# A new order of steps on the odd cores of a two-role encoder layer

## What was changed

Every role gets lists of its own. Even cores keep theirs. On odd cores the opening and the transition stage, which `part1` used to generate, become lists (`START`, `MID`), and `BESIDE` and `LAST` are permuted; the lists of the second pass are copied as they are. Operations, buffers and the rules for waits are the same.

```diff
+ORDERS["tail"]["START"] = """
+xb.0.0 rv.F.1 xa.0.0 xa.0.1 tp.0.0 xb.0.1 sq.F.1 sl.0.0 xs.F.1 dt.0 dq.0 tp.0.1 dp.0 xb.0.2 cu.0 ce.0 tr.F.1.0 xa.0.2
+ev.F.1.0 tp.0.2 xb.0.3 sl.0.1 ws.0.0 ev.F.1.1 sl.0.2 tr.F.1.1 xa.0.3 tp.0.3 ws.0.1 xb.0.4 xa.0.4 sl.0.3 tf.0.0 tp.0.4
+sl.0.4 ws.0.2 xb.1.0 xd.0.0 xa.1.0 hd.0 xd.0.1 hc.1 tp.1.0 bt.0 tb.0 tf.0.1 sq.F.2 rv.F.2 sl.1.0 ms.0 xb.1.1 dt.1
+xa.1.1 hu.0 xs.F.2 dq.1 tp.1.1 dp.1 xb.1.2 ws.0.3 cu.1 xa.1.2 ce.1 ev.F.2.0 tr.F.2.0 tp.1.2 sl.1.1 ws.1.0 tr.F.2.1
+ev.F.2.1 sl.1.2 tp.1.3 xa.1.3 xb.1.3 ws.1.1 xb.1.4 xa.1.4 sq.M.0 sl.1.3 ws.1.2 tp.1.4 sl.1.4 rv.M.0 tr.M.0.0 ev.M.0.0
+xs.M.0 ws.1.3 ev.M.0.1 tr.M.0.1
+""".split()
...
-BESIDE = """
-ev.F.0.0 me.-1.0 g.0.0 ge.0.0 sl.-1.4 mx.-1.1 ev.F.0.1 hc.0 tf.-1.0 xb.0.0 me.-1.1 tf.-1.1 xd.-1.0 tb.-1 xa.0.0 tp.0.0
-sl.0.0 v.0.0 xb.0.1 bt.-1 ms.-1 hd.-1 dt.0 xd.-1.1 vs.0.0 xa.0.1 sq.F.1 tp.0.1 dq.0 sl.0.1 u.0.0 xb.0.2 vn.0.0 ue.0.0
...
+ORDERS["tail"]["BESIDE"] = """
+ev.F.0.0 me.-1.0 ev.F.0.1 sl.-1.4 g.0.0 ge.0.0 mx.-1.1 tf.-1.0 me.-1.1 xb.0.0 tf.-1.1 xa.0.0 xd.-1.0 tb.-1 sl.0.0
+v.0.0 xb.0.1 ms.-1 hd.-1 xd.-1.1 bt.-1 tp.0.0 dt.0 xa.0.1 sq.F.1 vs.0.0 u.0.0 tp.0.1 dq.0 sl.0.1 ue.0.0 xb.0.2 hc.0
...
+    orders = ORDERS["tail" if nf else "head"]
...
-        part1(0)
-        part1(1)
-        for step in (("sq", "M", 0), ("rv", "M", 0), ("xs", "M", 0), ("tr", "M", 0, 0), ("ev", "M", 0, 0),
-                     ("tr", "M", 0, 1), ("ev", "M", 0, 1)):
-            add(True, *step)
+        for token in orders["START"]:
+            kind, rest = entry(token)
+            add(True, kind, *rest)
         for q in range((nf - 2) // 4):
             beside(2 + 4 * q, 3 * q)
...
-        part1(nf)
+        for token in orders["MID"]:
...
         last_of_part1(nf + 1)
```

More of the change, by code:

```diff
@@ L28 @@
 DT_BESIDE = [0, 1, 3]
-BESIDE = """
-ev.F.0.0 me.-1.0 g.0.0 ge.0.0 sl.-1.4 mx.-1.1 ev.F.0.1 hc.0 tf.-1.0 xb.0.0 me.-1.1 tf.-1.1 xd.-1.0 tb.-1 xa.0.0 tp.0.0
-sl.0.0 v.0.0 xb.0.1 bt.-1 ms.-1 hd.-1 dt.0 xd.-1.1 vs.0.0 xa.0.1 sq.F.1 tp.0.1 dq.0 sl.0.1 u.0.0 xb.0.2 vn.0.0 ue.0.0
-rv.F.1 xa.0.2 tp.0.2 g.0.1 u.0.1 ge.0.1 ue.0.1 xb.0.3 dp.0 xa.0.3 tp.0.3 xs.F.1 v.0.1 cu.0 ce.0 g.0.2 vs.0.1 sl.0.2
-ge.0.2 xb.0.4 xa.0.4 tp.0.4 tr.F.1.0 tr.F.1.1 ev.F.1.0 ev.F.1.1 sl.0.3 sq.M.1 sl.0.4 hc.1 rv.M.1 u.0.2 tf.0.0 xd.0.0
@@ L36 @@
[L36 to L45, removed]
@@ L46 @@
-ev.M.3.1 hd.2 g.2.2 ms.2 rv.F.4 ge.2.2 xb.3.3 dp.3 vn.2.1 xs.F.4 u.2.2 ue.2.2 cu.3 hu.2 xa.3.3 tp.3.3 g.2.3 ce.3 u.2.3
-ge.2.3 ue.2.3 sl.3.2 xb.3.4 mx.2.0 xa.3.4 sl.3.3 tp.3.4 tr.F.4.0 tr.F.4.1
-""".split()
-ALONE = """
+ORDERS = {"head": {}, "tail": {}}
+ORDERS["tail"]["START"] = """
+xb.0.0 rv.F.1 xa.0.0 xa.0.1 tp.0.0 xb.0.1 sq.F.1 sl.0.0 xs.F.1 dt.0 dq.0 tp.0.1 dp.0 xb.0.2 cu.0 ce.0 tr.F.1.0 xa.0.2
+ev.F.1.0 tp.0.2 xb.0.3 sl.0.1 ws.0.0 ev.F.1.1 sl.0.2 tr.F.1.1 xa.0.3 tp.0.3 ws.0.1 xb.0.4 xa.0.4 sl.0.3 tf.0.0 tp.0.4
@@ new lines @@
+v.0.0 xb.0.1 ms.-1 hd.-1 xd.-1.1 bt.-1 tp.0.0 dt.0 xa.0.1 sq.F.1 vs.0.0 u.0.0 tp.0.1 dq.0 sl.0.1 ue.0.0 xb.0.2 hc.0
+vn.0.0 rv.F.1 xa.0.2 g.0.1 tp.0.2 u.0.1 ge.0.1 ue.0.1 dp.0 xa.0.3 tp.0.3 xb.0.3 cu.0 xs.F.1 ce.0 g.0.2 vs.0.1 v.0.1
+sl.0.2 ge.0.2 xa.0.4 tp.0.4 xb.0.4 tr.F.1.0 tr.F.1.1 ev.F.1.0 ev.F.1.1 sl.0.3 sq.M.1 sl.0.4 xa.1.0 hc.1 ue.0.2 u.0.2
+xb.1.0 rv.M.1 hu.-1 tf.0.0 xd.0.0 g.0.3 ge.0.3 tr.M.1.0 xs.M.1 tp.1.0 ev.M.1.0 vn.0.1 u.0.3 ue.0.3 tf.0.1 tr.M.1.1
+xd.0.1 hd.0 xb.1.1 mx.0.0 tb.0 g.1.0 xa.1.1 ev.M.1.1 tp.1.1 dt.1 rv.F.2 me.0.0 sq.F.2 bt.0 ms.0 xb.1.2 sl.1.0 dq.1
@@ new lines @@
+xa.1.2 sl.1.1 v.1.0 tp.1.2 xb.1.3 hu.0 vs.1.0 dp.1 ge.1.0 mx.0.1 xa.1.3 tp.1.3 cu.1 ce.1 u.1.0 xs.F.2 ue.1.0 u.1.1
+xb.1.4 sl.1.2 vn.1.0 xa.1.4 g.1.1 tp.1.4 ge.1.1 hd.1 ue.1.1 me.0.1 v.1.1 sl.1.3 tr.F.2.0 tr.F.2.1 ev.F.2.0 sl.1.4
+ev.F.2.1 vs.1.1 tf.1.0 xd.1.0 hc.2 xb.2.0 xa.2.0 tp.2.0 xd.1.1 tb.1 g.1.2 bt.1 tf.1.1 sq.M.2 xb.2.1 rv.M.2 ms.1 dt.2
+ge.1.2 xa.2.1 tp.2.1 hu.1 sl.2.0 dq.2 sl.2.1 u.1.2 ue.1.2 xb.2.2 xs.M.2 xa.2.2 vn.1.1 g.1.3 ge.1.3 tp.2.2 tr.M.2.0
+ev.M.2.0 ue.1.3 u.1.3 tr.M.2.1 ev.M.2.1 dp.2 sq.F.3 rv.F.3 xs.F.3 xb.2.3 tp.2.3 mx.1.0 xa.2.3 cu.2 me.1.0 ce.2 v.2.0
@@ new lines @@
+xb.2.4 sl.2.2 sl.2.3 tp.2.4 xa.2.4 g.2.0 ge.2.0 tr.F.3.0 tr.F.3.1 ev.F.3.0 sl.2.4 ev.F.3.1 vs.2.0 mx.1.1 u.2.0 ue.2.0
+hc.3 tf.2.0 sq.M.3 xd.2.0 xb.3.0 g.2.1 u.2.1 xb.3.1 me.1.1 tf.2.1 rv.M.3 xa.3.0 xs.M.3 dt.3 ge.2.1 tb.2 tp.3.0 ue.2.1
+vn.2.0 tr.M.3.0 sl.3.0 xd.2.1 xa.3.1 dq.3 v.2.1 tp.3.1 bt.2 xb.3.2 ev.M.3.0 vs.2.1 sl.3.1 xa.3.2 tr.M.3.1 sq.F.4
+tp.3.2 ev.M.3.1 g.2.2 hd.2 ms.2 rv.F.4 ge.2.2 xb.3.3 dp.3 vn.2.1 xs.F.4 u.2.2 cu.3 ue.2.2 tp.3.3 hu.2 xa.3.3 g.2.3
+ce.3 u.2.3 ue.2.3 ge.2.3 sl.3.2 xb.3.4 mx.2.0 tr.F.4.0 sl.3.3 tp.3.4 tr.F.4.1 xa.3.4
@@ new lines @@
+""".split()
+ORDERS["tail"]["MID"] = """
+tf.-1.0 xa.0.0 xd.-1.0 hd.-1 xb.0.0 mx.-1.1 xd.-1.1 tf.-1.1 tp.0.0 ge.0.0 hc.0 bt.-1 me.-1.1 g.0.0 u.0.0 tb.-1 v.0.0
+sl.0.0 ue.0.0 vs.0.0 xa.0.1 hu.-1 vn.0.0 xb.0.1 ms.-1 dq.0 dt.0 ge.0.1 g.0.1 tp.0.1 dp.0 xb.0.2 cu.0 tp.0.2 xa.0.2
+ce.0 u.0.1 sq.M.1 sl.0.1 xa.0.3 v.0.1 rv.M.1 xb.0.3 vs.0.1 ue.0.1 g.0.2 xs.M.1 ge.0.2 tp.0.3 ev.M.1.0 tr.M.1.0 sl.0.2
+u.0.2 ue.0.2 xb.0.4 vn.0.1 sl.0.3 xa.0.4 tp.0.4 ge.0.3 g.0.3 sl.0.4 ue.0.3 u.0.3 tr.M.1.1 ev.M.1.1 me.0.0 mx.0.0
@@ L52 @@
+xb.0.5 xa.0.5 tp.0.5 sl.0.5
+""".split()
+ORDERS["head"]["ALONE"] = """
 sq.M.1 rv.M.1 xb.0.0 g.0.0 v.0.0 ge.0.0 u.0.0 mx.-1.1 xa.0.0 tp.0.0 xs.M.1 xb.0.1 g.0.1 sl.0.0 xa.0.1 vs.0.0 ue.0.0
@@ L56 @@
 """.split()
[L59 to L64, removed]
+ORDERS["head"]["LAST"] = """
+g.0.0 ge.0.0 mx.-1.1 me.-1.1 wss hl.1 hc.0 sq.M.1 rv.M.1 xs.M.1 v.0.0 vs.0.0 u.0.0 ue.0.0 vn.0.0 g.0.1 ge.0.1 dt.0
+dq.0 u.0.1 ue.0.1 tr.M.1.0 dp.0 ev.M.1.0 tr.M.1.1 v.0.1 mx.0.0 ev.M.1.1 cu.0 ce.0 dt.1 dq.1 g.0.2 ge.0.2 u.0.2 g.0.3
+u.0.3 vs.0.1 vn.0.1 ue.0.2 ge.0.3 ue.0.3 v.1.0 dp.1 me.0.0 vs.1.0 cu.1 xb.0.0 xa.0.0 tp.0.0 ce.1 g.1.0 ge.1.0 u.1.0
+xb.0.1 ue.1.0 vn.1.0 z.0.0 g.1.1 z.0.1 ze.0.0 u.1.1 ge.1.1 mx.0.1 g.1.2 ue.1.1 me.0.1 u.1.2 g.1.3 ze.0.1 u.1.3 sl.0.0
+mx.1.0 ge.1.2 xa.0.1 ue.1.2 ge.1.3 tp.0.1 xb.0.2 xa.0.2 sl.0.1 z.0.2 ze.0.2 ue.1.3 me.1.0 tp.0.2 sl.0.2 z.0.3 ze.0.3
 """.split()
-HALF0 = """
-hd tp.0 sc.0 xb.0 lx xa.0 sl.0 tb bt o.0 tx o.1 sc.1 em.0 mc xb.1 xa.1 tp.1 hc cb o.2 sc.2 sg.0 ew.0 sls mz shd o.3 sg.1
-ew.1 zs ms hu tp.2 xb.2 xa.2 em.1 z.0 oe ye.0 ym.0 ze.0 gg m2 z.1 ze.1 ye.1 ym.1 sl.1 sl.2 gl
+ORDERS["head"]["HALF0"] = """
+hd tp.0 sc.0 xb.0 lx xa.0 sl.0 tb bt o.0 tx o.1 sc.1 em.0 mc xb.1 xa.1 tp.1 hc cb o.2 sc.2 sg.0 ew.0 sls mz shd o.3
+sg.1 ew.1 zs ms hu tp.2 xb.2 xa.2 em.1 z.0 oe ye.0 ym.0 ze.0 gg m2 z.1 ze.1 ye.1 ym.1 sl.1 sl.2 gl
 """.split()
-HALF1 = """
+ORDERS["head"]["HALF1"] = """
 hd tp.0 sc.0 lx tb xb.0 tx bt xa.0 sl.0 o.0 o.1 sc.1 em.0 mc cb xb.1 xa.1 tp.1 hc o.2 sc.2 sg.0 sls mz ew.0 shd o.3 zs
@@ L77 @@
 """.split()
-END = """
+ORDERS["head"]["END"] = """
+tx.0.0 lx.0.0 cb.0.0 o.-1.1.0 mz.0.0 tb.0.0 bt.0.0 mc.0.0 zs.0.0 o.-1.1.1 sg.0.0.0 ew.0.0.0 em.0.0.0 o.-1.1.2 sg.0.0.1
+o.-1.1.3 ew.0.0.1 em.0.0.1 oe.-1.1 ym.0.0.0 ye.0.0.0 ym.0.0.1 ye.0.0.1 o.0.0.0 o.0.0.1 o.0.0.2 o.0.0.3 ms.0.0 oe.0.0
+hu.0.0
+""".split()
+ORDERS["tail"]["LAST"] = """
+g.0.0 hc.0 ge.0.0 mx.-1.1 me.-1.1 sq.M.1 rv.M.1 wss hl.1 v.0.0 u.0.0 vs.0.0 g.0.1 ue.0.0 xs.M.1 vn.0.0 dt.0 dq.0
+ge.0.1 u.0.1 ue.0.1 tr.M.1.0 v.0.1 mx.0.0 dp.0 ev.M.1.0 tr.M.1.1 ev.M.1.1 dq.1 ce.0 cu.0 dt.1 ge.0.2 g.0.2 vs.0.1
+u.0.2 vn.0.1 g.0.3 ue.0.2 ue.0.3 u.0.3 ge.0.3 v.1.0 dp.1 me.0.0 cu.1 vs.1.0 xb.0.0 xa.0.0 tp.0.0 ce.1 ge.1.0 g.1.0
+u.1.0 ue.1.0 vn.1.0 z.0.0 g.1.1 xb.0.1 z.0.1 ze.0.0 u.1.1 mx.0.1 g.1.2 ue.1.1 u.1.2 u.1.3 ge.1.1 ze.0.1 sl.0.0 me.0.1
+g.1.3 mx.1.0 ue.1.2 ge.1.2 xa.0.1 ge.1.3 xb.0.2 tp.0.1 sl.0.1 ue.1.3 xa.0.2 ze.0.2 sl.0.2 me.1.0 tp.0.2 z.0.2 ze.0.3
+z.0.3
+""".split()
+ORDERS["tail"]["HALF0"] = """
+hd tp.0 sc.0 xb.0 lx xa.0 sl.0 tb bt o.0 tx o.1 sc.1 em.0 mc xb.1 xa.1 tp.1 hc cb o.2 sc.2 sg.0 ew.0 sls mz shd o.3
+sg.1 ew.1 zs ms hu tp.2 xb.2 xa.2 em.1 z.0 oe ye.0 ym.0 ze.0 gg m2 z.1 ze.1 ye.1 ym.1 sl.1 sl.2 gl
+""".split()
+ORDERS["tail"]["HALF1"] = """
+hd tp.0 sc.0 lx tb xb.0 tx bt xa.0 sl.0 o.0 o.1 sc.1 em.0 mc cb xb.1 xa.1 tp.1 hc o.2 sc.2 sg.0 sls mz ew.0 shd o.3 zs
+gl ms sg.1 ew.1 em.1 hu tp.2 xb.2 xa.2 z.0 oe sl.1 ye.0 ze.0 z.1 ze.1 ym.0 sl.2 m2 gg ye.1 ym.1
+""".split()
+ORDERS["tail"]["END"] = """
 tx.0.0 lx.0.0 cb.0.0 o.-1.1.0 mz.0.0 tb.0.0 bt.0.0 mc.0.0 zs.0.0 o.-1.1.1 sg.0.0.0 ew.0.0.0 em.0.0.0 o.-1.1.2 sg.0.0.1
@@ L119, in add @@
             plan.append(step)
[L121 to L223, removed]
@@ L229, in beside @@
     def beside(k0, m0):
-        for token in BESIDE:
+        for token in orders["BESIDE"]:
             kind, rest = entry(token)
@@ L249, in alone @@
         first = m == nm - 2
-        for token in ALONE:
+        for token in orders["ALONE"]:
             kind, rest = entry(token)
@@ L270, in last_of_part1 @@
         with_dt[k], with_dt[k + 1] = m, s
-        for token in LAST:
+        for token in orders["LAST"]:
             kind, rest = entry(token)
@@ L298, in make_plan @@
         with_dt[nf] = nm - 2
-        part1(nf)
```

(14 more changed lines are left out.)

## The program it belongs to

```python
h = rms_norm(x, g_pre) * (1 + scale[:, None]) + shift[:, None]
z, xbc, dt_raw, u, v, gt = jnp.split(h @ w_in, [i1, i2, i3, i4, i5], axis=-1)
xbc, conv_new = causal_conv(xbc, conv_prev, conv_w, conv_b)       # width 4, then SiLU
y, ssm_new = ssd_scan(xs, softplus(dt_raw + dt_bias), a, bm, cm, ssm_prev)   # 16 heads x 64, state 128
ssd_out = (y + d_skip[:, None] * xs).reshape(bsz, L, SSD_WIDTH) * jax.nn.silu(z)
v_n = layer_norm(v, g_v, beta_v)
gmlp_out = jax.nn.silu(gt) * u * gmlp_spatial(v_n, w_s, b_s)      # 128 x 128 causal mixing, 8 groups
mix = jnp.concatenate([ssd_out, gmlp_out], axis=-1) @ w_out
out = x + gate[:, None] * rms_norm(mix, g_post)
```

## The kernel as it stood

| | |
|---|---|
| timed runs, median (lowest to highest) | 1519.37 us (1457.9 to 1622.52) |
| profiled execution, span | 1460.2 us, core 5 |
| TensorE matmuls, busy | 1305.0 us (89%) |
| VectorE / ScalarE / GpSimd busy | 956.0 / 831.7 / 675.3 us |
| chain that ended last | TensorE 74%, issue 6%, ScalarE 6%, VectorE 5%, GpSimd 4%, DMA 3% |

### Profiler output for the unedited kernel

The page is one execution under the profiler, slowest core; times in us unless marked ns, Lnnn a source line. Parts: engine busy times, 40 slices in busy tenths (PEclk is TensorE's granted clock), DMA queues, the critical chain, the costliest instruction groups (busy, mean ns, idle before and its releaser), DMA issues.

```text
span 1460.2 us, 32455 instructions; the slowest of 8 cores (1400.3 to 1460.2 us)
## 1 busy us (share of the span) xinstructions
PE 1305.0 (89%) x11138; PEld 939.1 (64%) x11138; DVE 956.0 (65%) x1946; ACT 831.7 (57%) x1443; POOL 675.3 (46%) x499
## 2 busy tenths in 40 slices
PE   3856789998999899989999899999999999999875
PEld 1444565767677677767767666676667666677542
DVE  0155474777778678877875647777777777777643
ACT  1045463656676667567655456666656666667541
POOL 0221341534353443343422346666666666666564
PEclk9867799999999999999999989999999999999998
DMA  6998121433353222122302322222212212221123
GB/s 176 226 191 203 44 76 41 122 111 95 80 145 88 73 74 99 48 74 88 102 30 88 112 97 78 88 88 74 87 68 79 86 55 79 88 88 66 45 68 116
DMA packets 71497, 136.41 MB, mean 93 GB/s; under 512 B 9213, under 2 KB 44039, under 8 KB 71327
## 3 DMA queue, kind: packets, MB, share of 16 engines
q1 hardware_dynamic: 51935, 98.01, 19.9%
q0 software_dynamic: 19392, 36.21, 11.3%
HBM read 116.83 MB, written 34.19 MB: 103 GB/s over the span
## 4 chain that ended last, share of the span: by engine, by line
PE 74%; issue 6%; ACT 6%; DVE 5%; POOL 4%; DMA 3%; SPq 1%; ACTq 0%; DVEq 0%; POOLq 0%
PE psX L1078 19%; PE psG L1036 16%; PE psO L1279 14%; PE psO L1102 7%; POOL xs L879 2%; DMA wx<-w_in 2%; PE psG L1244 2%; PE psQ L1254 2%; PE psG L1049 2%; DVE acc L1624 2%; PE psG L1152 2%; ACT xs L1333 1%; PE psQ L1263 1%; ACT hT L1360 1%; PE psO L1004 1%
## 5 line engine op out<-in xcount | busy, mean ns | idle before, releaser
L1624 DVE SCALAR_TENSOR_TENSOR acc<-psX,smallc,acc 128x256 f32<-128x256 f32 (+1 forms) x1056 | 436.8, 473 | 153.4 <-ACT acc L1387 151.1
L1078 PE MATMUL psX<-hT,wx 128*128 128x259 bf16 (+1 forms) x2816 | 349.2, 278 | 11.5 <-DVE acc L1624 9.5
L1078 PEld LDWEIGHTS psX<-hT,wx 128*128 128x128 bf16 x2816 | 270.7, 99 | 69.6 <-issue 15.1
L1387 ACT ACTIVATE acc<-psX,smallc 128x256 f32<-128x256 f32 (+1 forms) x352 | 193.6, 562 | 156.5 <-PE psX L1078 155.5
L971 POOL TENSOR_TENSOR EW<-EW,mCBT 128x1024 bf16<-128x1024 bf16 x58 | 122.7, 2126 | 108.3 <-ACT EW L1523 108.2
L864 POOL TENSOR_TENSOR small<-small,smallc 128x2 f32<-128x2 f32 (+1 forms) x33 | 23.0, 697 | 286.8 <-DVE small L1564 286.8
L1036 PE MATMUL psG<-hM,wg 128*128 128x256 bf16 (+1 forms) x960 | 115.9, 276 | 11.5 <-ACT hT L1360 4.9
L1409 ACT ACTIVATE bufA<-acc 128x512 bf16<-128x512 f32 (+1 forms) x132 | 80.4, 623 | 78.3 <-DVE acc L1624 77.4
L1036 PE MATMUL psG<-hM,wu 128*128 128x256 bf16 (+1 forms) x960 | 111.1, 269 | 12.7 <-ACT hT L1360 8.4
L879 POOL TENSOR_TENSOR xs<-xin,small 128x1024 bf16<-128x1024 f32 x63 | 118.0, 1893 | 2.9
L1036 PE MATMUL psG<-hT,wz 128*128 128x256 bf16 (+1 forms) x960 | 111.6, 274 | 2.7 <-ACT EW L1523 2.7
(11 more groups left out here) (187 smaller groups left out, 2175.1 us busy)
## 6 DMA issues: line engine op xcount, KB each, us to landing
xin<-xq SPq DMA_DIRECT2D x64, 512.0 KB, 4.3
res<-xq SPq DMA_DIRECT2D x28, 512.0 KB, 4.8
yc<-res POOLq DMA_DIRECT2D x28, 512.0 KB, 3.0
ada<-w_ada SPq DMA_DIRECT2D x8, 1024.0 KB, 10.8
ht_scr<-hM SPq DMA_DIRECT2D x14, 512.0 KB, 2.8
gc_scr<-bufC SPq DMA_DIRECT2D x14, 512.0 KB, 3.1
hT<-ht_scr SPq DMA_DIRECT2D x14, 512.0 KB, 4.2
gC<-gc_scr SPq DMA_DIRECT2D x14, 512.0 KB, 3.6
```

What stands on the lines that cost most here:

```text
L1078: r = e.matmul(dst, lhsT=wx[:, kc, (2 * t + c) * 128:(2 * t + c + 1) * 128], rhs=hT[g % 2][:, kc, 4:132] if g == nf + nm else hT[g % 2][:, ...
L1387: e.activation(out=dst, in_=src, func=AF.Identity, scale=cw[:, i, 3:4], bias=cb[:, i:i + 1]).then_inc(acc_full, 1)
L1624: op = e.scalar_tensor_tensor(out=dst, in0=src, scalar=cw[:, i, k:k + 1], in1=dst, op0=ALU.mult, op1=ALU.add)
```

## Forecast, written ahead of the run

The odd cores end last and TensorE keeps all its matmuls, so only its idle time can move. 1458 - 7 - 1 - 4 = 1446, given as 1449 us since a pipeline seldom keeps all of an early gain; range 1430 to 1478.

## On the chip

New time over old: 1.0055, so slower.

The changed kernel takes 1465.7 us (median of five runs), the kernel before 1457.9 us (likewise); the ratio is 1.0055, with a 95% interval of 1.0041 to 1.007. It is slower by 0.55%, some 8 us.

What follows compares the result with a forecast made beforehand.

Steps and rivals of the forecast that it cites:

- The opening: End of the opening on odd cores: last projection tile ahead of bias matmuls, squares ahead of last SiLUs; transposes 7 us earlier.
- hoisted evictions: Earlier in the opening: evictions moved in front of tap work may give 1 or 2 us more; the sum takes 1.
- The four-pair blocks: Four-pair blocks: TensorE's order changes in four places only; 4 us less of its idle, with 8 us either way.
- The strongest way to the other side: Halo copy behind GpSimd's 1.9 us state decay, later row norms: 3 us more waiting in each of 14 stages, 1492 us.

## Afterwards

### Why the prediction was wrong

**The opening: right.** The forecast was that running the last projection tile ahead of the bias matmuls, and the squares ahead of the last SiLUs, brings the first transposes of the own part forward by 7 us. They came 6.1 us earlier on an odd core whose start was the same, and the new opening alone made the kernel 0.41% faster (ratio 0.9959, interval 0.9937 to 0.998), so some 6 us, between 3 and 9, reach the end. The further 1 us for hoisted evictions is too small to be told from the noise.

**The four-pair blocks: wrong, and this is the step that failed.** The forecast took 4 us less of TensorE idle, because TensorE's order changes in four places only, and put the moved steps of VectorE and ScalarE at nothing ("ScalarE and VectorE swap neighbours"). TensorE's order does change in four places only; the loss came from VectorE's. With the old block list put back the changed kernel fell from a ratio of 1.0055 to one of 0.9964: the permuted list costs some 13 us (give or take 4). The sum was 1458 - 7 - 1 - 4; the runs say 1458 - 6 + 13. For the transition stage and `LAST` the difference of 0.7 us between two runs is far inside their intervals; the mean odd core has 2.9 us there.

**The main cause is one VectorE step moved ahead of two others.** The product of the spatial mixing, `me.1.1`, 1.22 us, stood behind the variance of the next row norm (`rv.M.3`) and the taps of a convolution tile, and was moved ahead of both. Moved back, alone, it brought the changed kernel from 1.0055 to 0.999 (1458.1 us), some 9.5 of the 13 us; moved forward, alone, in the kernel before it cost 0.69% (1467.3 us, interval 1.0051 to 1.0087). VectorE's own work is the same in either order; the price is paid by TensorE, at the end of a way through three engines:

1. `rv.M.3` comes later, so GpSimd starts the 3.74 us of row scaling later. Counted from the start of the projection tile ahead of it on TensorE, the scaling begins 3.9 us behind it instead of 2.8.
2. Behind the scaling on GpSimd stands a 0.55 us power step of the layer norm, and VectorE waits for it: 2.0 us instead of 0.7.
3. Behind that wait on VectorE stands XDD, the product for the state update, though its own input has been ready for 0.8 us. XDD frees the PSUM bank that TensorE's next transposes need, and TensorE waits 1.5 to 1.6 us in each of the four blocks, where it waited 1.1 us in the first and 0.4 in the others: 3.9 us more together.
4. The granted clock falls behind that stretch. In the changed kernel TensorE was busy 3.51 of 5 us, and then the next tile, the 16 matmuls of the v tile, took up to 5.3 us instead of 3.6. There are 16 such places, four odd cores with four blocks each: 13 were slow in the changed kernel, one in the kernel before, none with the step put back. That is 4.3 us more for each odd core, up to 1.7 us for a tile.

The Trainium skill, "TensorE: Matmul & The Clock Gate", section "Architectural detail: the array is 16× 32×32, not 1× 128×128", calls the queues of ScalarE and VectorE "strict FIFO". The trace agrees: XDD started 0.09 us after the small step that had waited 2.0 us. The same page, section "A second HAM failure mode: psum-queue depth-cycling", tells of a kernel whose TensorE idles briefly and often between groups of matmuls while it cycles through PSUM banks, and loses clock by it. This case agrees in part: a wait of 1.5 us for a bank stood ahead of the 5.3 us tile, but as the next paragraph shows such a wait was not always followed by a drop.

**What makes the clock fall stays open.** With the step moved in the old kernel the wait was the same 1.5 us, TensorE did the same matmuls ahead of it, and 12 of 16 tiles behind it kept their 3.6 us. Over all the traces, 30 of the 48 tiles behind a wait of 1.5 to 1.6 us were slow, three of the eight behind one of 0.95 to 1.13 us, and none behind one of 0.4 to 0.9 us. So the long wait went with the drop, and did not bring it every time; that it is the cause of the drop is inferred from the step having been moved both ways, and what decides between two equal waits is not shown.

**The strongest way to the other side: half right.** It named the halo copy behind the 1.9 us state decay and the later row norms, at 3 us in each of 14 stages. TensorE never waited for the halo copy in the blocks, before or after. A later row norm was indeed the start of the loss, but in two places of a block and not in every stage, and in the dearer one not by its own rows being late: GpSimd's queue carried the delay into the layer norm. 13 us, not 42.

**The rest of the blocks' loss, some 4 us,** is argued from the traces only, and by the time of the slowest core it is not clear of the noise (give or take 4 us; the mean odd core has 3.9 us). It is what is left between the kernel with the step put back and the one with the old block list. The transposes of the second M pair of a block wait 7.8 us per core in sum for GpSimd's scaling instead of 4.0, since another row norm's variance stands behind a u product that waits for TensorE, and the decay sums wait 1.5 us where they waited none; against that 2.8 us of waiting ahead of a gate tile are gone. The swap of the one projection tile with the transposes, tried both ways, moved nothing that was measured (ratio 1.0007 alone in the kernel before).

**The size of the whole.** Losses and gains cancel to 0.55%, so the time of 1465.7 us fell within the range, on the other side of the kernel before than forecast. That it came so near is this cancellation: the blocks' term alone was off by some 17 us (4 less forecast, 13 more found).

### What to carry to other kernels

When a list fixes the order on every engine, read each engine's order by itself, and not only that of the busy one: ask of every wait what stands behind it in the same queue, because that work inherits the wait. Before a short step is put ahead of one that another engine waits for, look at what that engine has to give back soon after. And a gain in one stage and a loss in another are to be priced apart: the new opening was worth 0.41% and was hidden by the loss in the blocks, most of it from one step.

### What the runs showed of the hardware

A wait of TensorE of 1.5 to 1.6 us was followed by a drop of the granted clock in 13 of 16 places of the changed kernel, and in 4 of 16 of a kernel with the same wait in another order of steps, with TensorE busy 3.5 of the 5 us before in both. In the changed kernel 3.9 us more of waiting for each odd core came with 4.3 us more of matmul time.

Odd cores began their first transposes anywhere from 60.4 to 68.7 us in these profiles, though the steps ahead of them are the same in all kernels. On the seven cores that began at 64.5 us or later, TensorE had waited 2.1 to 4.6 us for a weight transfer (`ada<-w_ada`) shortly before. As the slowest core sets the time, such a start can move a single execution by several microseconds (in one profile the late core ended 9 us behind the other three), and comparisons of one core are only safe between cores that started alike.
